# Weights streamed as plain fp32 products in two halves of the PE array, in place of a high/low split, in a gated LRU, pooling and Fourier block on 8 cores

## The chip, the cores and the metric

The kernel runs on all 8 cores of one Trainium2 chip: two dies of four cores. Every core computes 64 of the 512 tokens, and reads every weight matrix from device memory for it. The metric is the device time of the slowest core, in microseconds (us).

## What is computed

One layer of a diffusion block over 512 tokens and 256 context tokens, D_MODEL = 2048, all in fp32. The parts that matter here:

```python
mod = silu_c @ w_ada[l] + b_ada[l]                      # 2048 x 12288
u = _modulate(_rms_norm(x, norm1_g[l]), sh1, sc1)
xa, ya, xb, xc, gl = jnp.split(u @ w_in, [I_YA, I_XB, I_XC, I_G], axis=-1)   # 2048 x 9216
h_f, h_b = _bidir_rglru(xa, ...)                        # conv, 2 gates per head, 2 scans over all tokens
lru_out = ((h_f + h_b) * jax.nn.gelu(ya)) @ w_lru_out   # 1024 x 2048
pool_out = _multiscale_pool(xb, rows, w_pool, pool_scale)
four_out = _fourier_mix(xc, w_fourier)                  # 2-D FFT, then 512 x 2048
merged = g_lru * lru_out + g_pool * pool_out + g_four * four_out
x = x + g1 * (merged @ w_out)                           # 2048 x 2048
gate, up = jnp.split(_modulate(_rms_norm(x, norm2_g), sh2, sc2) @ w_ffn_in, 2, axis=-1)  # 2048 x 11264
x = x + g2 * ((jax.nn.silu(gate) * up) @ w_ffn_out)     # 5632 x 2048
return _rms_norm(x, norm_f_g)
```

The recurrence needs xa of all tokens, and the Fourier mixer needs xc of all tokens; each core computes these two for all tokens, and all else for its own 64.

## The kernel before

**The stream.** The weights arrive in 368 entries in the order of use (`ORDER`). 316 are 1 MiB each (128 partitions x 2048 columns), 52 are 256 KB (512 columns). SP issues them all into a ring: `RING` = 6 buffers of 8 KB a partition, of which the last is cut in four for the small entries until these have passed, and then up to `LATE` = 5 more buffers in regions whose first use is over: two in the input region behind the last wide entry, one in `c_row`, two in the LRU region behind the first out entry. `slots()` gives each entry the buffer that was free first; SP waits until the entry that was in it has been used.

**Three kinds of entries.** A *panel* entry holds four contraction tiles (k) of 512 output columns. The stationary operand is a tile of the core's own activations, 64 tokens, and the weights stream through. The panels: `ada` (8, the columns of shift and scale of the first norm), `xb`, `ya`, `pool`, `gate_pool`, `gate_four`, `four`, `gate_lru`, `lru`, `out`, `ff_gate`, `ff_up`, `down`. A *wide* entry (48, small, L677) holds four tiles of 128 columns of xc or xa: here the weights are stationary and all 768 tokens stream, in high and low halves; 4 entries make a Fourier group or an LRU head. An *ada_v* entry (64) holds a row block of w_ada turned round: DVE multiplies it with the silu of c and sums (L1062).

**The split.** A weight piece of 1024 columns goes to ACT, which copies its high part as fp32r into `w_hi` (L826, a ring of four), then to DVE, which writes the low part in place (L1052), then to PE, which multiplies the stationary operand with both (L671, L672). The stationary operand itself is 128 columns wide: 64 columns of the tokens' high part and 64 of their low part (`u2`, `lru2`, `merged2`, `v2`, `h2`), so the two halves of the result's partitions are two parts of the same sum. Some entries (the third of each ada and gate_lru panel, and those marked n in `MIX`) are multiplied in plain fp32 from where they landed (L659), with no work of ACT and DVE; these are *native*.

**After a panel.** ACT copies the result out of PSUM (L844), PE multiplies it with `pair`, two identity matrices stacked (L712), which turns it and adds its two halves; then ACT or DVE uses the columns. For a head of the recurrence, each of two directions is a chain: PE gates (L747, L748), ACT tanh, decay and square roots (L908 to L931), DVE scan (L1178 to L1187); then own (L1193 to L1198). The first wide entry of a head waits for the convolution of the head before (`conv_done`), since both use the same PSUM bank.

**What sets the order.** `MIX` fixes the order of the 164 entries of the mixer stage. `plan()` walks through the entries with a clock for each engine and assumed costs (`T_HIGH`, `T_LOW`, `T_SPLIT`, `T_NATIVE`, `T_WIDE`), and puts each small task (turn, use, conv, gates, decay, roots, scan, own) at the entry at which its inputs are ready by these clocks, or at the latest at the entry that needs it (`needs`). Each engine then works through its own list in this fixed order. A clock moves on with the entries on which its engine has work:

```python
moved, until = True, clock[eng] + T_STEP
while moved and clock[eng] < until:
    ready = [name for name, (_, before) in pending.items() if name[0] == eng
             and not any(b in pending for b in before) and all(done.get(b, 0) <= clock[eng] + T_SLACK for b in before)]
```

Of the kernel before, what the change touches and what calls it, by code (L numbers as in the profile page):

```python
# [19 lines left out]
F32 = mybir.dt.float32  # L20
F32R = mybir.dt.float32r
# [4 lines left out]
P = 128  # L26
# [22 lines left out]
RING = 6  # L49
ENTRY = 2048  # L50
SMALL = 512
UNIT = 1024
HI_RING = 4

LATE_INPUT, LATE_LRU, LATE_VECTOR = 2, 2, 1
# [6 lines left out]
MIX = "vnnvvnwnnwnnwvmwwvvwvwvwmwvvvvwwvwmvwwvvvmwnwvmmwvmvvwvmvwmwvvmwvvnwmvwvvvwmnwwvmwvvnmwvnvmmwwvnvwwmvvnwvwwvvmnvvwmwwvwwvvvmvmnnnmvwnmvvnwvmwvvvnwnmvmnwvwwvvnmwnvvv"  # L62
# [3 lines left out]
T_HIGH, T_LOW, T_SPLIT, T_NATIVE = 0.95, 1.14, 0.87, 3.4  # L66
# [28 lines left out]
NATIVE = {"ada": (2,), "gate_lru": (2,)}  # L95

# [20 lines left out]

MIX_NATIVE = {entry for entry, kind in zip(entries_of(MIXER), (kind for kind in MIX if kind in "mn")) if kind == "n"}


def native(entry):

    return entry in MIX_NATIVE or (entry[0] == "panel" and entry[2] in NATIVE.get(PANELS[entry[1]][0], ()))


# [5 lines left out]


def units(entry):

    if entry[0] == "ada_v" or native(entry):
        return []
    w = min(UNIT, width(entry))
    return [(a, w) for a in range(0, width(entry), w)]
# [15 lines left out]
SQUARE_STEP, ROOT_STEP, NORM_STEP = 1, 2, 3  # L154
SPREAD_STEP, SILU_STEP = 3, 4
# [5 lines left out]
UNITS_BEFORE, NATIVE_BEFORE, VEC_BEFORE = {}, {}, {}  # L161
_u = _n = _v = 0
for _e in ORDER:
    UNITS_BEFORE[_e], NATIVE_BEFORE[_e], VEC_BEFORE[_e] = _u, _n, _v
    _u += len(units(_e))
    _n += native(_e)
    _v += _e[0] == "ada_v"
# [34 lines left out]
def panel_jobs(p):  # L202
# [18 lines left out]
    if what == "xb":  # L221
        jobs += [(("dve", "pool_sums"), 4.0, [("dve", "use", p)]),
                 (("act", "pool_split"), 0.4, [("dve", "pool_sums")]),
                 (("dve", "pool_split"), 0.4, [("act", "pool_split")])]
    if what == "lru":
        jobs += [(("act", "split", p), 0.4, [("dve", "use", p)]), (("dve", "split", p), 0.4, [("act", "split", p)])]
# [8 lines left out]
def wide_jobs(g):  # L235

    if g < GROUPS:
# [3 lines left out]
                (("pe", "four_tokens", g), 3.4, [("act", "four_channels", g), ("dve", "four_split", g - 1)]),  # L241
                (("act", "four_split", g), 0.3, [("pe", "four_tokens", g)]),
                (("dve", "four_split", g), 0.3, [("act", "four_split", g)])]
    h = g - GROUPS
    jobs = [(("dve", "conv", h), 4.5, [("dve", "scan", h - 2, 1), ("pe", "four_tokens", GROUPS - 1)])]
    for d in range(2):
        before = (h, 0) if d else (h - 1, 1)
        jobs += [(("pe", "gates", h, d), 2.6, [("dve", "conv", h), ("dve", "four_split", GROUPS - 1), ("act", "gates", *before)]),
# [4 lines left out]
    return jobs + [(("dve", "own", h), 2.0, [("dve", "scan", h, 1), ("act", "use", PANEL_AT["ya", h // PT])]),  # L253
                   (("act", "own_split", h), 0.3, [("dve", "own", h)]),
                   (("dve", "own_split", h), 0.3, [("act", "own_split", h)])]


def needs(entry):
# [9 lines left out]
    if what == "pool":  # L268
        before.append(("dve", "pool_split"))
    if what == "four":  # L270
        before.append(("dve", "four_split", GROUPS - 1))
    if what == "lru":
        before += [("dve", "own_split", h) for h in range(HEADS)]
    if what == "out":
        before.append(("dve", "split", PANEL_AT["lru", c]))
# [3 lines left out]
def plan():  # L279
# [26 lines left out]
    for s, entry in enumerate(ORDER):  # L306
# [5 lines left out]
        first = len(unit_high)  # L312
        cost = [w / UNIT for _, w in units(entry)]
        for eng in ("act", "dve", "pe"):
# [12 lines left out]
            for i, w in enumerate(cost):  # L327
                u = first + i
                if eng == "act":
                    free = unit_used[u - HI_RING] if u >= HI_RING else 0  # L330
                    clock["act"] = max(clock["act"], landed, free) + T_HIGH * w
# [1106 lines left out]
```

## Time and profile before

| | us |
|---|---|
| median of 3 runs | 1121.56 (1120.76 to 1123.54) |
| span of the profiled execution, slowest core (core 5) | 1114.4 |
| spans of cores 0 to 7 | 1104.2, 1112.2, 1104.7, 1111.6, 1102.9, 1114.4, 1113.4, 1109.4 |
| PE busy / DVE busy / ACT busy, core 5 | 960.6 / 900.1 / 718.0 |
| bytes moved, core 5 | 356.41 MB, 320 GB/s over the span |
| first product with c_parts, lru, merged, v, h | 11.4, 635.0, 655.7, 720.4, 972.9 |

The span is the time from the first to the last instruction of the core; the time of a run is some 7 us longer (the profiled execution's own time is not given apart from its span). The page's slices show the transfer engines busy nearly everywhere, PE at 7 to 9 tenths and DVE at 7 to 9 tenths. PE's granted clock is full in most slices (mean 0.954 on core 5).

### The profile page before, as it was taken

Reading aid. Unit: us, or ns where it says so; the run is one execution under the profiler, and the core shown is the slowest. Engines: PE = TensorE matmul, PEld = TensorE weight load, DVE = VectorE, ACT = ScalarE, POOL = GpSimd, SP = SyncE. Lnnn points to the kernel's source line nnn. Section 1 sums busy time; section 2 is a strip of 40 time slices with the busy share of each in tenths; the row PEclk is TensorE's granted clock in tenths of the full one; section 3 lists DMA queues with packets and bytes.
Section 4 is the critical chain, followed back from the end, with each engine's and each line's share of the span. In section 5 each row is a group of like instructions: output and inputs, shape, how many; then the busy total and the mean of one; then the engine's idle time right before and its main releaser. Section 6 shows DMA issues by size and latency. Waiting matters only on the chain.

```text
span 1114.4 us, 11229 instructions; the slowest of 8 cores (1102.9 to 1114.4 us)
## 1 busy us (share of the span) xinstructions
PE 960.6 (86%) x3896; PEld 660.5 (59%) x3896; DVE 900.1 (81%) x1011; ACT 718.0 (64%) x903; POOL 0.2 (0%) x4
## 2 busy tenths in 40 slices
PE   5999889989889998989988788799998877877786
PEld 3665547767667766656765566566565555545554
DVE  2487798868889989899887797688998777787886
ACT  5565474333557745687488776587887777766665
POOL 0000000000000000000000000000000000000000
PEclk9999989989899998999899898799999999999998
DMA  9999999999998797999899999899999999999994
GB/s 285 334 294 345 344 321 328 340 337 322 330 296 275 265 293 258 315 308 335 297 301 349 345 336 345 314 296 344 346 337 344 342 344 340 340 348 337 343 341 179
DMA packets 55784, 356.41 MB, mean 320 GB/s; under 512 B 6193, under 2 KB 6449, under 8 KB 14769
## 3 DMA queue, kind: packets, MB, share of 16 engines
q1 hardware_dynamic: 54578, 353.61, 93.4%
q10 hardware_dynamic: 1152, 2.10, 0.6%
q8 instruction: 32, 0.52, 0.2%
q14 instruction: 22, 0.18, 0.1%
HBM read 355.16 MB, written 0.52 MB: 319 GB/s over the span
## 4 chain that ended last, share of the span: by engine, by line
PE 34%; DMA 32%; DVE 21%; ACT 8%; issue 5%; SPq 0%; DVEq 0%; ACTq 0%
DMA w_raw<-in_stream 28%; PE bank L671 8%; DVE w_lo L1052 7%; PE bank L672 6%; PE bank L659 5%; ACT w_hi L826 4%; DVE w_raw L1062 3%; PE bank L698 3%; DMA late_raw<-in_stream 3%; PE bank L699 2%; PE bank L701 2%; DVE late_lo L1052 2%; PE bank L779 1%; PE bank L712 1%; PE bank L747 1%
## 5 line engine op out<-in xcount | busy, mean ns | idle before, releaser
L826 ACT ACTIVATE w_hi<-w_raw 128x1024 fp32r<-128x1024 f32 (+1 forms) x336 | 317.2, 985 | 244.5 <-DMA w_raw<-in_stream 166.6
L1052 DVE TENSOR_TENSOR w_lo<-w_raw,w_hi 128x1024 fp32r<-128x1024 f32 (+1 forms) x336 | 368.8, 1138 | 116.4 <-ACT w_hi L826 115.6
L1052 DVE TENSOR_TENSOR late_lo<-late_raw,w_hi 128x1024 fp32r<-128x1024 f32 x146 | 171.9, 1221 | 39.4 <-ACT w_hi L826 38.9
L671 PE MATMUL bank<-w_hi,v 128*128 128x512 f32 x352 | 157.3, 447 | 36.1 <-DVE w_lo L1052 12.2
L826 ACT ACTIVATE w_hi<-late_raw 128x1024 fp32r<-128x1024 f32 x146 | 146.4, 1052 | 38.9 <-DMA late_raw<-in_stream 34.6
L1062 DVE SCALAR_TENSOR_TENSOR w_raw<-w_raw,c_row 128x2048 f32<-128x2048 f32 x64 | 145.6, 2285 | 18.8 <-DMA w_raw<-in_stream 18.8
L698 PE MATMUL bank<-u_hi,w_hi 128*128 128x512 f32 x320 | 120.5, 377 | 21.0 <-DVE w_lo L1052 13.3
L671 PEld LDWEIGHTS bank<-w_hi,v 128*128 128x128 f32 x352 | 67.2, 191 | 101.5 <-DVE w_lo L1052 37.6
L699 PE MATMUL bank<-u_lo,w_hi 128*128 128x512 f32 x320 | 109.1, 357 | 0.0
L659 PE MATMUL bank<-w_raw,u 128*128 128x512 f32 x208 | 96.0, 609 | 7.2 <-DVE u L1285 5.4
L671 PE MATMUL bank<-w_hi,h 128*128 128x512 f32 x176 | 78.5, 446 | 26.2 <-DVE w_lo L1052 14.9
L701 PE MATMUL bank<-u_hi,w_lo 128*128 128x512 f32 x320 | 93.0, 356 | 0.0
L698 PEld LDWEIGHTS bank<-u_hi,w_hi 128*128 128x128 f32 x320 | 62.8, 196 | 41.3 <-issue 15.9
L672 PE MATMUL bank<-w_lo,v 128*128 128x512 f32 x192 | 75.9, 395 | 0.0
L671 PE MATMUL bank<-w_hi,u 128*128 128x512 f32 x132 | 60.0, 455 | 18.1 <-DVE w_lo L1052 7.3
L712 PEld LDWEIGHTS bank<-const,turned 128*128 128x128 f32 x520 | 68.3, 193 | 10.7 <-issue 5.8
L659 PEld LDWEIGHTS bank<-w_raw,u 128*128 128x128 f32 x208 | 39.8, 195 | 50.0 <-issue 47.0
L699 PEld LDWEIGHTS bank<-u_lo,w_hi 128*128 128x128 f32 x320 | 62.9, 197 | 10.2 <-issue 1.4
L671 PEld LDWEIGHTS bank<-w_hi,h 128*128 128x128 f32 x176 | 33.6, 191 | 59.7 <-DVE w_lo L1052 29.5
L712 PE MATMUL bank<-const,turned 128*128 128x64 f32 x520 | 65.6, 269 | 2.2 <-issue 2.2
L672 PE MATMUL bank<-late_lo,v 128*128 128x512 f32 x160 | 65.0, 406 | 0.0
L844 ACT ACTIVATE turned<-bank 128x512 f32<-128x512 f32 x65 | 38.3, 592 | 32.0 <-PE bank L672 31.3
(193 smaller groups left out, 1317.2 us busy)
## 6 DMA issues: line engine op xcount, KB each, us to landing
w_raw<-in_stream SPq DMA_DIRECT2D x242, 1024.0 KB, 12.7
late_raw<-in_stream SPq DMA_DIRECT2D x74, 1024.0 KB, 25.8
w_raw<-in_small SPq DMA_DIRECT2D x52, 256.0 KB, 9.4
x_all<-in_x_all SPq DMA_DIRECT2D x4, 1536.0 KB, 19.2
gate_w<-in_gate_weights ACTq DMA_DIRECT2D x8, 256.0 KB, 7.6
own_f<-in_x_own SPq DMA_DIRECT2D x1, 512.0 KB, 26.1
x_res<-in_x_own SPq DMA_DIRECT2D x1, 512.0 KB, 13.4
out<-result SPq DMA_DIRECT2D x2, 256.0 KB, 2.1
```

Of the source, the lines that this page charges most:

```text
L659: ins = pe.matmul(bank[:, p % 2, :], rows.bitcast(F32), raw(entry, i * PW, PW), start=k == 0, stop=k == last_k)
L671: pe.matmul(bank[:, p % 2, :], rows, w_hi[:, u % HI_RING, i * PW:i * PW + PW], start=k == 0, stop=False)
L672: ins = pe.matmul(bank[:, p % 2, :], rows, lows(entry, first + i * PW, PW), start=False, stop=k == last_k)
L698: pe.matmul(bank[:, b, 0:z - a], high, u_hi[:, k, a:z], start=k == 0, stop=False)
L699: pe.matmul(bank[:, b, 0:z - a], high, u_lo[:, k, a:z], start=False, stop=False)
L701: ins = pe.matmul(bank[:, b, 0:z - a], low, u_hi[:, k, a:z], start=False, stop=k == KT - 1)
L712: ins = pe.matmul(cols[:, t, :], turned[:, p % 2, t * P:t * P + P], pair, start=True, stop=True)
L747: pe.matmul(bank[:, 6 + g, :], weights, xcv(h)[:, 0:T], start=True, stop=True)
L826: act.activation(w_hi[:, u % HI_RING, 0:w], raw(entry, first, w), ACT.Copy).then_inc(hi_done, 1)
L844: act.activation(turned[:, p % 2, :], bank[:, p % 2, :], ACT.Copy).then_inc(evacuated, 1)
L1052: dve.tensor_tensor(lows(entry, first, w), raw(entry, first, w), w_hi[:, u % HI_RING, 0:w].bitcast(F32), ALU.subtract).then_inc(lo_done, 1)
L1062: dve.scalar_tensor_tensor(src, src, 1.0, c_row[:, :], ALU.mult, ALU.mult, accum_out=mod2[:, a - G1, t:t + 1]).then_inc(ada_v_done, 1)
```

## The change

All panel entries are multiplied in plain fp32 straight from the ring. The stationary operand is now 64 columns, the tokens alone, and a product goes to one half of PSUM's partitions: even contraction tiles to partitions 0 to 63 (the left half of the array's columns), odd ones to 64 to 127. The turn with `pair` adds the halves, as it did. The wide entries keep their split.

```diff
-RING = 6
+RING = 7
-LATE_INPUT, LATE_LRU, LATE_VECTOR = 2, 2, 1
+LATE_INPUT, LATE_LRU, LATE_VECTOR = 6, 2, 1
-T_HIGH, T_LOW, T_SPLIT, T_NATIVE = 0.95, 1.14, 0.87, 3.4
+T_HIGH, T_LOW, T_PANEL = 0.5, 0.6, 2.2
-SQUARE_STEP, ROOT_STEP, NORM_STEP = 1, 2, 3
-SPREAD_STEP, SILU_STEP = 3, 4
+SQUARE_STEPS = {1 + k // 2: (k, k + 1) for k in range(0, KT, 2)}
+SUM_STEP, ROOT_STEP, NORM_STEP = 9, 9, 10
+SPREAD_STEP, SILU_STEP = 10, 11
+X_STEPS = {1 + q: q for q in range(4)}
...
-            elif kind != "ada_v" and eng == "pe":
-                if native(entry):
-                    clock["pe"] = max(clock["pe"], landed) + T_NATIVE
+            elif kind == "panel" and eng == "pe":
+                clock["pe"] = max(clock["pe"], landed) + T_PANEL * width(entry) / ENTRY
...
             def panel(entry):
-                u = UNITS_BEFORE[entry]
-                for first, w in units(entry):
-                    pe.wait_ge(lo_done, u + 1)
-                    for i in range(w // PW):
...
-                        pe.matmul(bank[:, p % 2, :], rows, w_hi[:, u % HI_RING, i * PW:i * PW + PW], start=k == 0, stop=False)
-                        ins = pe.matmul(bank[:, p % 2, :], rows, lows(entry, first + i * PW, PW),
-                                        start=False, stop=k == last_k)
+                has_landed(pe, entry)
+                for i in range(width(entry) // PW):
+                    k = c * KC + i
+                    rows, ready = stationary(p, k)
+                    if i == 0:
+                        pe.wait_ge(*ready)
+                    if what == "pool":
+                        ins = pe.matmul(bank[:, p % 2, :], rows, raw(entry, 0, PW), start=True, stop=True)
+                    else:
+                        half = slice(k % 2 * OWN, k % 2 * OWN + OWN)
+                        ins = pe.matmul(bank[half, p % 2, :], rows, raw(entry, i * PW, PW), start=k < 2, stop=k >= last_k - 1)
+                ins.then_inc(panel_used, 1)
...
-        u2 = place("u2", u2_at, [KT, 2 * OWN], F32R)
+        x_own, own_u = new("x_own", [KT, OWN]), new("own_u", [KT, OWN])
...
-                if entry == ("panel", PANEL_AT["gate_lru", 1], 0):
-                    sp.wait_ge(unit_used, units_through(("wide", GROUPS + HEADS - 1, 3)))
-                    sp.dma_start(x_res[:, :, :], x_own_in).then_inc(res_landed, 16)
```

With the split go all the tasks that halved a stationary operand: `own_input`, `own_split`, `four_split` (its copy out of PSUM stays, as `four_out`), `pool_split`, `split` of lru and ff_up, and the halving of v in `norm2`; the products read `own_u`, `lru_own`, `four_own`, `pooled`, `merged`, `v_f` and `hid` themselves. `x_own` stays in memory, so the second load of the own tokens (`x_res`) goes. The tokens for the norm arrive one quarter ahead of each of entries 1 to 4 instead of all ahead of entry 1, and their squares are summed on PE two tiles ahead of each of entries 1 to 8 instead of all ahead of entry 1. `MIX` keeps the places of all entries; every m becomes n.

**Where the order moves.** The list of ACT around entries 145 to 148, the last wide entry of head 4 and the first of head 5, before: the decay and roots of head 2's second direction (the last names `lt`, `la`, `ld`), then the high parts of entries 145, 146, 147 and 148.

```order
L922 ACTIVATE lt<-la,c_116 128x768
L923 ACTIVATE la<-la,c_116 128x768
L924 ACTIVATE ld<-la 128x768
L930 ACT_TABLE_LOAD
L930 ACTIVATE ld<-ld,quarter 128x768
L931 ACTIVATE lt<-lt 128x768
L826 ACTIVATE w_hi<-w_raw 128x512
L826 ACTIVATE w_hi<-w_raw 128x1024 x2
L844 ACTIVATE turned<-bank 128x512
L826 ACTIVATE w_hi<-w_raw 128x512 x2
```

And now, with the high parts of 145 and 147 first:

```order
L766 ACTIVATE w_hi<-w_raw 128x512 x2
L834 ACT_TABLE_LOAD
L834 ACTIVATE la<-bank,prm 128x512
L834 ACTIVATE la<-bank,prm 128x256
L834 ACTIVATE lb<-bank,prm 128x512
L834 ACTIVATE lb<-bank,prm 128x256
L769 DMA gate_w<-in_gate_weights 128x512
L848 ACTIVATE lt<-la,c_108 128x768
L849 ACTIVATE la<-la,c_108 128x768
L850 ACTIVATE ld<-la 128x768
L856 ACT_TABLE_LOAD
L856 ACTIVATE ld<-ld,quarter 128x768
```

ACT's gates, decay and roots of that direction, which stood ahead of entry 145, now stand behind entry 147, whose product waits for the convolution that follows their scan on DVE. The same holds for the first wide entry of head 6.

The list of ACT at the end of the recurrence, before: decay and roots of head 7's second direction, amid high parts of gate_lru entries and the copies of their panels (`turned`).

```order
L922 ACTIVATE lt<-la,c_116 128x768
L923 ACTIVATE la<-la,c_116 128x768
L924 ACTIVATE ld<-la 128x768
L826 ACTIVATE w_hi<-late_raw_88 128x1024 x2
L930 ACT_TABLE_LOAD
L930 ACTIVATE ld<-ld,quarter 128x768
L931 ACTIVATE lt<-lt 128x768
L844 ACTIVATE turned<-bank 128x512
L826 ACTIVATE w_hi<-w_raw 128x1024 x2
L844 ACTIVATE turned<-bank 128x512
```

Now, with the copies of two panels first, then decay and roots of head 6's second direction and the gates of head 7 (all that follows in the recurrence stands behind these, without a copy between):

```order
L779 ACTIVATE turned<-bank 128x512 x2
L848 ACTIVATE lt<-la,c_108 128x768
L849 ACTIVATE la<-la,c_108 128x768
L850 ACTIVATE ld<-la 128x768
L856 ACT_TABLE_LOAD
L856 ACTIVATE ld<-ld,quarter 128x768
L857 ACTIVATE lt<-lt 128x768
L834 ACT_TABLE_LOAD
L834 ACTIVATE la<-bank,prm 128x512
L834 ACTIVATE la<-bank,prm 128x256
L834 ACTIVATE lb<-bank,prm 128x512
L834 ACTIVATE lb<-bank,prm 128x256
```

The copies of the gate_lru panels have moved ahead, and three half heads stand behind the second copy of this first row.

PE's list at the gates of head 7's second direction, before: the gates and then split products of gate_lru (nine more gate_lru entries stand ahead of the first product with lru).

```order
L747 MATMUL bank<-const,gate_w 128x512
L748 MATMUL bank<-const,gate_w 128x256
L747 MATMUL bank<-const,gate_w 128x512
L748 MATMUL bank<-const,gate_w 128x256
L671 MATMUL bank<-w_hi,u_71 128x512
L672 MATMUL bank<-w_lo,u_71 128x512
L671 MATMUL bank<-w_hi,u_71 128x512
L672 MATMUL bank<-w_lo,u_71 128x512
```

And now, with 64x512 the new form of a panel's product:

```order
L611 MATMUL bank<-w_raw,own_u 64x512 x8
L611 MATMUL bank<-late_raw_88,own_u 64x512 x4
L611 MATMUL bank<-w_raw,own_u 64x512 x8
L649 MATMUL bank<-const,turned 128x64 x4
L684 MATMUL bank<-const,gate_w 128x512
L685 MATMUL bank<-const,gate_w 128x256
L684 MATMUL bank<-const,gate_w 128x512
L685 MATMUL bank<-const,gate_w 128x256
L611 MATMUL bank<-w_raw,lru_own 64x512 x4
L611 MATMUL bank<-late_raw_80,lru_own 64x512 x4
L649 MATMUL bank<-const,turned 128x64 x4
```

The gates have moved from the seventh gate_lru entry to behind the sixteenth and last, next to the first product with lru_own, which needs all eight heads.

## Rows read from the trace of the kernel before

**Rows 1.**** The page, its first line, all cores.
```profile
span 1114.4 us, 11229 instructions; the slowest of 8 cores (1102.9 to 1114.4 us)
```

**Rows 2.**** Windows by stage, core 5: busy us (x), PEclk, DMA share, GB/s.
```profile
0.00:180.00 180.00, 156.03 (x526) 93.95 (x527) 120.13 (x149) 102.81 (x126) 0.20 (x4) 0.95 0.97 322
180.00:460.00 280.00, 253.18 (x1178) 197.17 (x1177) 235.99 (x284) 144.02 (x204) 0.00 (x0) 0.95 0.91 302
460.00:740.00 280.00, 241.03 (x958) 169.31 (x957) 237.25 (x284) 201.27 (x273) 0.00 (x0) 0.91 0.95 324
740.00:860.00 120.00, 111.37 (x451) 71.40 (x449) 108.30 (x103) 96.68 (x112) 0.00 (x0) 1.00 1.00 339
860.00:1080.00 220.00, 175.40 (x693) 112.96 (x692) 174.28 (x168) 152.66 (x169) 0.00 (x0) 0.99 1.00 343
```

**Rows 3.**** Windows of the mixer stage and behind the second norm, core 5.
```profile
136.00:590.00 454.00, 409.76 (x1756) 297.50 (x1755) 391.70 (x477) 263.33 (x375) 0.00 (x0) 0.95 0.92 308
...
720.00:725.00 5.00, 3.85 (x9) 2.58 (x9) 4.26 (x10) 3.57 (x6) 0.00 (x0) 0.50 0.07 29
```

**Rows 4.**** Groups: line engine op out<-in shapes xcount | busy us, mean ns | idle before.
```profile
L1052 DVE TENSOR_TENSOR w_lo<-w_raw,w_hi 128x1024 fp32r<-128x1024 f32 x284 | 334.2, 1221 | 107.3 <-ACT w_hi L826 106.6
...
L826 ACT ACTIVATE w_hi<-w_raw 128x1024 fp32r<-128x1024 f32 x284 | 284.9, 1051 | 184.8 <-DMA w_raw<-in_stream 166.6 <-PE bank L672 9.8 <-PE bank L701 8.0
...
L1062 DVE SCALAR_TENSOR_TENSOR w_raw<-w_raw,c_row 128x2048 f32<-128x2048 f32 x64 | 145.6, 2285 | 18.8 <-DMA w_raw<-in_stream 18.8
...
L1052 DVE TENSOR_TENSOR w_lo<-w_raw,w_hi 128x512 fp32r<-128x512 f32 x52 | 34.8, 685 | 9.1 <-ACT w_hi L826 9.0
```

**Rows 5.**** Windows, lines L659 (PE), then L1052 (DVE), mixer stage.
```profile
136.00:590.00 454.00, 95.85 (x208) 39.80 (x208) 0.95 0.92 308
...
136.00:590.00 454.00, 97.73 (x106) 0.95 0.92 308
```

**Rows 6.**** Timeline: start us, us, engine, line; plain products, then the last split ones.
```profile
44.07 3.59 PE L659 MATMUL bank<-w_raw,c_parts 128*128 128x512 f32 x8
...
1103.87 0.40 PE L672 MATMUL bank<-w_lo,h 128*128 128x512 f32 x1
...
1103.88 0.19 PEld L671 LDWEIGHTS bank<-w_hi,h 128*128 128x128 f32 x1
...
1104.34 0.39 PE L672 MATMUL bank<-w_lo,h 128*128 128x512 f32 x1
```

**Rows 7.**** Timeline, ACT, then DVE: one half head of the recurrence.
```profile
378.48 1.28 ACT L908 ACT_TABLE_LOAD   x1
...
379.77 1.05 ACT L908 ACTIVATE la<-bank,prm 128x512 f32<-128x512 f32 x2
...
381.88 1.03 ACT L922 ACTIVATE lt<-la,c 128x768 f32<-128x768 f32 x1
...
386.87 0.83 ACT L931 ACTIVATE lt<-lt 128x768 f32<-128x768 f32 x1
...
375.16 1.08 DVE L1196 TENSOR_REDUCE lt<-lb 128x64 f32<-128x512 f32 x1
...
391.32 1.28 DVE L1187 TENSOR_TENSOR_SCAN lb<-la,lb 128x512 f32<-128x512 f32 x1
...
394.73 3.49 DVE L1169 SCALAR_TENSOR_TENSOR const<-bank,prm,const 128x510 f32<-128x510 f32 x6
```

**Rows 8.**** Timeline, PE, gates of one half head.
```profile
445.10 1.02 PE L747 MATMUL bank<-const,gate_w 128*128 128x512 f32 x2
...
447.25 0.59 PE L748 MATMUL bank<-const,gate_w 128*128 128x256 f32 x2
```

**Rows 9.**** PE by tile: ns min/median/max, first to last start us.
```profile
L672 PE MATMUL bank<-w_lo,merged x40: 387/394/628, 656.0 to 711.9; 128*128 128x512 f32 x40
...
L671 PE MATMUL bank<-w_hi,v x352: 387/398/796, 720.4 to 971.4; 128*128 128x512 f32 x176
```

**Rows 10.**** Timeline, ACT, high half of the last entry.
```profile
1100.03 2.01 ACT L826 ACTIVATE w_hi<-w_raw 128x1024 fp32r<-128x1024 f32 x2 [0.45 <-DMA w_raw<-in_stream]
```

More of the change, by code:

```diff
@@ L130, in width @@
     return ENTRY
[L133 to L138, printed above, removed]
 def stream_order():
@@ L221, in panel_jobs @@
     if what == "xb":
[L222 to L226, printed above, removed]
+        jobs.append((("dve", "pool_sums"), 4.0, [("dve", "use", p)]))
     return jobs
@@ L268, in needs @@
     if what == "pool":
-        before.append(("dve", "pool_split"))
+        before.append(("dve", "pool_sums"))
     if what == "four":
-        before.append(("dve", "four_split", GROUPS - 1))
+        before.append(("act", "four_out", GROUPS - 1))
     if what == "lru":
-        before += [("dve", "own_split", h) for h in range(HEADS)]
+        before += [("dve", "own", h) for h in range(HEADS)]
     if what == "out":
-        before.append(("dve", "split", PANEL_AT["lru", c]))
+        before.append(("dve", "use", PANEL_AT["lru", c]))
     return before
@@ L311, in plan @@
         landed = dma + T_LANDING
-        first = len(unit_high)
-        cost = [w / UNIT for _, w in units(entry)]
+        u = len(unit_high)
         for eng in ("act", "dve", "pe"):
@@ L371, in plan @@
             add(use, "use", p)
-            if what == "ff_up":
-                add(use + 1, "split", p)
             if (what, j) == ("ada", len(ADA) - 1):
@@ L501, in build @@
         ones = new("ones", [P])
-        cvec = new("cvec", [KT, 2])
         shift1 = new("shift1", [KT, 2])
@@ L646, in panel @@
                 what, j, n = PANELS[p]
-                last_k = {"pool": 1, "four": GROUPS, "lru": HEADS, "down": HT}.get(what, KT) - 1
+                last_k = {"pool": 0, "four": GROUPS - 1, "lru": HEADS - 1, "down": HT - 1}.get(what, KT - 1)
                 if c == 0 and p >= 2:
                     pe.wait_ge(evacuated, p - 1)
-                if native(entry):
-                    has_landed(pe, entry)
-                    for i in range(KC):
-                        k = c * KC + i
-                        rows, ready = stationary(p, k)
-                        if k == 0:
-                            pe.wait_ge(*ready)
-                        ins = pe.matmul(bank[:, p % 2, :], rows.bitcast(F32), raw(entry, i * PW, PW), start=k == 0, stop=k == last_k)
-                    ins.then_inc(native_used, 1)
@@ L773, in task, with squares_sums @@
                     sums(PT * j, PT * j + PT, sum2_done if part == "out" else sum_f_done)
-            def squares_sums():
-                for k in range(KT):
+            def squares_sums(ks):
+                for k in ks:
                     pe.wait_ge(squared, k + 1)
@@ L1037, in _ @@
                     input_high(entry[2])
-                if entry and units(entry):
+                if entry and entry[0] == "wide":
                     high(entry)
@@ L1212, in norm2 @@
                 link(dve.reciprocal(r2[:, :], r2[:, :]))
-                def normed_quarter(q):
+                for q in range(4):
                     tiles = slice(PT * q, PT * q + PT)
@@ L1335, in _ @@
                     ada_v(entry)
-                elif entry and units(entry):
+                elif entry and entry[0] == "wide":
                     low(entry)
```

314 lines of the change are left out of this document (109 added, 205 removed).

## The prediction, made before the changed kernel had run

> **What bounds the kernel now.** I read the spans of the cores first, then the windows by stage, the groups of instructions, and last the timeline at the places where a queue waits. The profiled execution spans 1114.4 us on its slowest core [rows 1]; the median of the runs is 1121.56 us, so some 7.2 us lie outside the span. My sum starts from the span and adds these 7.2 us unchanged.
>
> The windows [rows 2] show the transfer engines busy 97% of the first 180 us, 91% to 460, 95% to 740 and 100% from there on, at 339 to 343 GB/s. Every core reads all weights, 353.6 MB on the main queue. So the kernel is a stream, and an edit of an engine's work is worth only the time in which it lets the stream stand still. That time is 180 x 0.03 + 280 x 0.09 + 280 x 0.05 = 5.4 + 25.2 + 14.0 = **44.6 us**. It is the most that more regular engines can give back. About 7 us of it stand around the second norm (7% busy in 720 to 725 [rows 3]), some 36 us in the mixer stage, 136 to 590 us (92% of 454 us [rows 3]).
>
> In that stage PE is busy 409.8 us and DVE 391.7 us of 454 [rows 3]; a stage of 308 GB/s x 454 us = 140 MB would take 409 us at 342 GB/s. Both engines stood at the stream's own limit, and each works in a fixed order, so any wait of the one reaches the ring of six buffers. From 740 on the engines have room: a 1 MiB entry takes 1.049 MB / 342 GB/s = 3.07 us to arrive, and the split entries there keep pace.
>
> **The change, part by part.**
>
> *Splitting goes away.* 430 high/low pieces of 1024 columns go: on DVE 1.22 us each and on ACT 1.05 us [rows 4], so 525 us of DVE and some 450 us of ACT. After 740 us this lies beside the stream and is worth nothing. In the mixer stage the low halves took 97.7 us of DVE [rows 5], of which the 52 pieces of 512 columns, 34.8 us [rows 4], stay: 63 us go, which leaves 392 - 63 = 329 us for a stream of 409. DVE stops being a bound there. The small splits of the stationary operands (u2, lru2, merged2, v2, h2) go too; they lie beside other work but at the norm and the tail.
>
> *PE's price of a panel entry.* A split product starts every 0.235 us (two of them from 1103.87 to 1104.34 [rows 6]) and an entry has eight: 1.88 us. The plain form already in the kernel took 3.59 us for four products of eight records, 3.41 when entries follow each other, since the last record runs 0.18 us past the next start [rows 6]. No row shows two halves of the array at work together, so I bound it: 1.7 us if even and odd tiles overlap fully (half of 3.41), 3.6 if not at all. Each product is two passes of about 0.43 us; in order, the second pass of an even tile and the first of an odd tile can run side by side, so each further product adds 0.43 us. I take 1.9 us, the full overlap plus one weight load of 0.19 us [rows 6] for the start. The weight loads in these rows begin while a matmul with the same rows of the array is running (1103.88, inside the matmul of 1103.87), which speaks for overlap in the new form. "TensorE: Matmul & The Clock Gate" of the Trainium skill, in Part 3 (The mechanism), says that a weight load overlaps running matmuls only where its row group differs. By that rule both halves, which share their rows, would take turns, and the entry would cost 3.4 us or more; the rows disagree with its "only" for whole-array loads.
>
> *PE in the mixer stage.* The 26 plain entries there (208 records) cost 95.9 us [rows 5], some 27 split ones 27 x 1.88 = 51. They become 53 x 1.9 = 101, so PE goes from 410 to 364 us, 89% of the stream's 409. The wide products stay as they are, in high and low halves.
>
> *The planner's order.* It is recomputed with new costs, and this takes part of the gain back. In two places a wide entry (the first of heads 5 and 6) now waits behind a recurrence step which used to be done earlier. Its price from [rows 7]: table load and tanh of the gates to the end of the square roots, 378.48 to 387.70 = 9.2 us; the scan step, which ends at 392.60, 4.9; the convolution, 3.5 for its last six operations and some 1.3 for the first two, 4.8; so 19 us, and 21 at the second, where one more scan comes first. The own part (four operations, some 2.7 us, of which the reduction is 1.08 [rows 7]) and a row product of 2.3 us [rows 4] follow before a buffer is free, so 24 to 26 us. The ring of seven (six big buffers, one cut in four) covers 6 x 3.07 plus one to three small ones, 19 to 21 us. With some 2 us for a new issue to arrive, 6 and 9 us are left: **15 us idle** against 36 now.
>
> *The end of the recurrence.* In the stretch of gate_lru panels ACT has no splits by which the planner's clock for it moves on, so the last steps are all put at the first lru entry, where PE waits for all heads. The copy of a panel (0.6 us) waits for the turn after the last gate_lru entry. Behind it stand one half head from its decay on (381.88 to 392.60 [rows 7] = 10.7 us), own 2.7, gates of head 7 3.4, PE's second gates 2.7 (445.10 to 447.84 [rows 8]), their tanh without a table load 2.1, two more halves of 10.7 us, and own 2.7: **46 us** in which PE stands. The buffers free by then are 14 (seven and six of the input region, one of the c row), 14 x 3.07 = 43 us. Counted from the arrival of the last gate_lru entry, PE frees one after 3 + 46 + 2 us, and the stream stands for about **10 us**. PE then has 24 x 1.9 + turns, sums and four waits for merged (about 1 us each), 66 us, plus 7.5 for the norm (8.5 now, 711.9 to 720.4 [rows 9], less the split of v), against 24 x 3.07 = 74 us of stream: it holds its backlog of some 13 entries to the second norm, no more. With two buffers more from there (16), the present loss of 7 us at the norm is not repeated.
>
> *FFN and down.* 132 entries ran from 720.4 to 1104.7 us [rows 6, 9]. PE needs 132 x 1.9 + 26 turns of about 1 = 277 us of some 384. Cover: 107 us. Nothing is gained or lost; this cover is gone only from (384 - 26) / 132 = 2.7 us per entry.
>
> *Start.* Tokens arrive in four steps between the weights, and the squares are spread over eight entries, which removes PE's block of 24 us; seven buffers carry the reciprocal of 5.4 us. I leave 2 of the 5.4 us idle. The products now wait for one DVE step and no split of own_u, which the ring covers anyway.
>
> *x_res.* The second load of the own tokens goes: 128 x 1024 fp32, 0.52 MB at 342 GB/s, **-1.5 us**.
>
> *Tail.* After the last entry had landed (1100.03), splitting and products took until 1104.73, 4.7 us [rows 6, 10]; now four products, 1.9 us, and some 0.4 until the last has drained: **-2.4 us**. The chain behind it (turn, residual, squares, norm, store) stays.
>
> *Sum.* Idle stream 44.6 goes to 2 + 15 + 10 = 27: -17.6. With -1.5 and -2.4 it is -21.5 us: 1114.4 + 7.2 - 21.5 = **1100 us**. Cores differ by 11.5 us in span [rows 1], and the slowest decides; I leave that as it is. Bounds: no idle at all would be 1121.6 - 44.6 - 3.9 = 1073; the present idle, 1118.
>
> **The rivals.**
>
> *A, serial halves.* The two halves take turns, at 3.41 us or more per entry. For it: no row shows them together, and the page's rule named above. Against it: the loads that overlap. FFN and down would take 132 x 3.41 + 30 = 480 instead of 384, +96; the 40 entries before them, 36 of them split now, +1.5 us each less some waits that go, +40; the mixer stage, with 27 x 1.53 = 41 us more on PE but no splits, +10: 1121.6 + 146 - 4 = **1264 us**, slower. It decides above 2.7 us per entry.
>
> *B, half an overlap, on top of the late recurrence.* At 2.5 us an entry, FFN still hides it, but the stage before it does not: 24 entries behind the 46 us wait cost 14 us more, the mixer's PE goes to 397 of 409 us and gives about 12 us of new idle: **1126 us**, slower by a little. For it: exposed weight loads of 0.19 us, two per product, would add 1.5 us to an entry.
>
> *C, the waits are covered.* DVE has 80 us of slack and may reach the two wide entries with its own work ahead, so that the 15 us and 10 us shrink to about 11 in sum: **1086 us**. For it: the 7 us at the norm show that the ring hides a wait of 8.5 us but for its last part. Against it: the places are in ACT's order, which no slack moves.
>
> **How the numbers follow.** My forecast (1100, itself between 1090 and 1114) gets 0.50, C 0.25, B 0.15, A 0.10. A measurement of this kernel tells some 0.3% from no change, so "same" is 1118.2 to 1124.9. Faster: all of C, 0.95 of the forecast, a fifth of B: 0.25 + 0.475 + 0.03 = 0.755, say 0.75. Same: 0.08, from B and the forecast's edge. Slower: A and 0.07 of B, 0.17. The range leaves out A, the upper part of B and a little below C: 1080 to 1124.
>
> **What the profile after would show.** Right: L611 records of the even and the odd tile overlapping, an entry in 1.7 to 2.1 us; DMA share 100% from 740 on; dips near the first wide entries of heads 5 and 6 and one of about 10 us before the first lru product, after a wait of PE of some 45 us on DVE's own step; no dip at the second norm; 2 us less from the last landing to the end. Wrong: an entry over 2.7 us (A), PE out of idle time in the mixer stage (B), no dips at all (C), or a stream that at 100% busy moves fewer than 340 GB/s, which nothing here foresees.

## The result, and the profile after

The changed kernel takes 1137.3 us (median of four runs, 1133.1 to 1143.7) against 1122.6 us before, on the same chip: a ratio of 1.0119 (95% interval 1.0096 to 1.0143). It is slower by 1.2%; 1100 us was forecast, and the range ended at 1124. A few executions fall into a slower state, with a lower granted clock on one die; all ratios here leave those out, among them one of these four runs (1143.7 us) and one of the three of experiment 4 (1552.1 us).

The windows by stage come first, for core 6, the slowest (columns as in [rows 2]: start and end, length, busy us of PE, its weight loads, DVE, ACT and POOL, granted clock, DMA share, GB/s), behind the page's span line:

```profile
span 1134.7 us, 9878 instructions; the slowest of 8 cores (1116.2 to 1134.7 us)
```
```profile
0.00:180.00 180.00, 142.24 (x533) 59.57 (x534) 62.93 (x105) 52.28 (x74) 0.20 (x4) 0.89 0.98 321
180.00:460.00 280.00, 241.71 (x1170) 172.26 (x1171) 189.91 (x227) 91.92 (x140) 0.00 (x0) 0.93 0.91 305
460.00:740.00 280.00, 191.26 (x827) 96.26 (x824) 120.08 (x160) 113.25 (x174) 0.00 (x0) 0.82 0.85 291
740.00:860.00 120.00, 115.63 (x471) 44.89 (x472) 7.93 (x23) 13.00 (x23) 0.00 (x0) 0.79 1.00 336
860.00:1080.00 220.00, 162.73 (x742) 55.31 (x738) 5.52 (x17) 11.50 (x22) 0.00 (x0) 0.99 1.00 339
...
136.00:590.00 454.00, 374.91 (x1735) 247.42 (x1735) 315.04 (x393) 191.10 (x285) 0.00 (x0) 0.89 0.89 299
```

PE, DVE and ACT all do less than in [rows 2, 3], and the transfer engines stand longer. Before, the share was 0.97, 0.91 and 0.95 up to 740 us; now it is 0.98, 0.91 and 0.85. From 740 on both are at 1.00, before at 339 and 343 GB/s, now at 336 and 339. So the loss is again idle stream, and finer windows say where it lies:

```profile
300.00:430.00 130.00, 109.63 (x550) 75.47 (x548) 98.96 (x122) 68.15 (x96) 0.00 (x0) 0.96 0.91 304
430.00:460.00 30.00, 26.95 (x134) 20.29 (x136) 18.30 (x23) 0.91 (x2) 0.00 (x0) 0.88 0.60 216
460.00:520.00 60.00, 37.92 (x170) 22.30 (x167) 34.70 (x42) 34.32 (x51) 0.00 (x0) 0.80 0.70 236
520.00:650.00 130.00, 96.14 (x417) 49.37 (x417) 67.30 (x87) 54.61 (x80) 0.00 (x0) 0.89 0.95 325
650.00:700.00 50.00, 21.46 (x90) 8.49 (x90) 12.14 (x14) 21.10 (x37) 0.00 (x0) 0.71 0.64 236
```

Length times (1 - share) gives 12 us up to 430, 12 to 460, 18 to 520, 6 to 650 and 18 to 700; with 4 us in the first 180 that is **70 us**, against 44.6 before. The sum of the prediction holds with it: 1114.4 - 44.6 + 70 - 3.9 (x_res and tail) = 1135.9, and the span is 1134.7. The rate at 100% busy is 1% lower than before, which is some 3 us of the 340 from 740 to 1080. The prediction named a rate under 340 GB/s there as a sign of being wrong; it is a small one, and no run follows it up.

The place at the first wide entry of head 6. Two scans, a convolution and head 3's own part stand in one block of DVE's list. Lines of PE, ACT and DVE, in order of time:

```profile
441.34 0.59 PE L685 MATMUL bank<-const,gate_w 128*128 128x256 f32 x2
...
459.07 0.60 ACT L779 ACTIVATE turned<-bank 128x512 f32<-128x512 f32 x1 [33.66 <-PE bank L611]
...
467.70 2.29 DVE L973 SCALAR_TENSOR_TENSOR w_raw<-w_raw,c_row 128x2048 f32<-128x2048 f32 x1 [19.22 <-DMA w_raw<-in_stream]
...
468.07 0.83 ACT L857 ACTIVATE lt<-lt 128x768 f32<-128x768 f32 x1
...
470.52 0.95 DVE L1075 SCALAR_TENSOR_TENSOR lb<-lb,const 128x768 f32<-128x768 f32 x1
...
481.25 0.96 DVE L1075 SCALAR_TENSOR_TENSOR lb<-lb,const 128x768 f32<-128x768 f32 x1 [5.87 <-ACT lt L857]
...
487.31 3.49 DVE L1066 SCALAR_TENSOR_TENSOR const<-bank,prm,const 128x510 f32<-128x510 f32 x6
...
490.90 0.77 PE L635 MATMUL bank<-u_hi,w_hi 128*128 128x512 f32 x1 [22.08 <-DVE const L1066]
...
499.78 1.94 PE L611 MATMUL bank<-w_raw,own_u 128*64 128x512 f32 x8
```

What to see: PE's gates were done at 441.9, but ACT took them up only behind a panel's copy (L779), which waited 33.7 us for that panel's last product. ACT's gates, decay and roots follow at 459.7 to 468.9, so they begin some 18 us behind PE's. DVE meanwhile waited 19 us for a weight that came late, because the stream had stood; its first scan starts at 470.5, 1.6 us behind the end of ACT's roots, so the weight alone did not hold it. PE waits 22.1 us, until the convolution ends at 490.8. Then PE does wide products and gates, and the panel entry whose buffer SP needs comes only at 499.8. The waits of SP between 400 and 520 us (total, times, longest) show the queue held for 31 us by this product:

```profile
SPq L563 <- PE bank L611: 57.5, 10, 31.3
```

The end of the recurrence, in PE's timeline:

```profile
627.63 1.94 PE L611 MATMUL bank<-w_raw,own_u 128*64 128x512 f32 x8 [1.10 <-DMA w_raw<-in_stream]
629.50 1.10 PE L649 MATMUL bank<-const,turned 128*128 128x64 f32 x8
646.82 2.04 PE L684 MATMUL bank<-const,gate_w 128*128 128x512 f32 x2 [16.21 <-ACT lb L834]
...
678.57 3.68 PE L611 MATMUL bank<-w_raw,lru_own 128*64 128x512 f32 x8 [26.30 <-DVE lru_own L1095]
```

From 630.6 to 678.6 PE does only the gates of one direction. Two of their products took 2.0 us where [rows 8] have 1.02, and the panel entry after the wait took 3.68 us where the one at 627.63 took 1.94. The granted clock was 0.50, the lower of the two levels (1.2 GHz, against 2.4 GHz), in both stretches, after PE had stood for 16 and 26 us:

```profile
640.00:650.00 10.00, 3.19 (x5) 1.85 (x6) 4.47 (x6) 2.00 (x4) 0.00 (x0) 0.50 1.01 353
...
670.00:680.00 10.00, 1.43 (x4) 0.60 (x6) 7.38 (x9) 2.99 (x7) 0.00 (x0) 0.50 0.00 0
```

### The profile page after: what moved, and what is told of

Read it like the earlier page. It is cut to its first block, busy times and chain, and to the rows that moved or that the text cites. A ratio compares the mean times of both kernels' runs of the same rounds, so it can differ in the third digit from the quotient of the medians.

```text
span 1134.7 us, 9878 instructions; the slowest of 8 cores (1116.2 to 1134.7 us)
## 1 busy us (share of the span) xinstructions
PE 890.3 (78%) x3896; PEld 440.2 (39%) x3896; DVE 390.8 (34%) x544; ACT 285.8 (25%) x439; POOL 0.2 (0%) x4
## 4 chain that ended last, share of the span: by engine, by line
PE 43%; DMA 40%; DVE 9%; issue 4%; ACT 2%; SPq 1%; DVEq 0%; ACTq 0%
PE bank L611 23%; DMA w_raw<-in_stream 23%; DMA late_raw<-in_stream 14%; PE bank L635 4%; PE bank L649 4%; PE bank L636 4%; PE bank L638 4%; DMA w_raw<-in_small 3%; DVE w_raw L973 2%; PE bank L684 2%; PE bank L685 1%; DVE lb L1084 1%; DVE lb L1077 1%; PE bank L716 1%; DVE lb L1075 1%
## 5 line engine op out<-in xcount | busy, mean ns | idle before, releaser
L779 ACT ACTIVATE turned<-bank 128x512 f32<-128x512 f32 x65 | 38.7, 596 | 540.9 <-PE bank L611 460.4
L611 PE MATMUL bank<-w_raw,own_u 128*64 128x512 f32 x424 | 106.4, 635 | 13.3 <-DMA w_raw<-in_stream 9.1
L611 PE MATMUL bank<-late_raw,v_f 128*64 128x512 f32 x384 | 99.0, 654 | 20.7 <-DMA late_raw<-in_stream 10.5
L611 PE MATMUL bank<-w_raw,v_f 128*64 128x512 f32 x320 | 84.1, 663 | 11.2 <-DMA w_raw<-in_stream 8.2
L611 PE MATMUL bank<-w_raw,c_cols 128*64 128x512 f32 x256 | 69.3, 681 | 23.4 <-DMA w_raw<-in_stream 20.8
L611 PE MATMUL bank<-late_raw,hid 128*64 128x512 f32 x208 | 51.9, 621 | 22.9 <-DMA late_raw<-in_stream 20.3
L766 ACT ACTIVATE w_hi<-w_raw 128x512 fp32r<-128x512 f32 x48 | 30.0, 627 | 152.4 <-DMA w_raw<-in_small 152.4
L611 PEld LDWEIGHTS bank<-late_raw,v_f 128*64 128x64 f32 x384 | 28.3, 147 | 83.6 <-issue 57.5
L638 PEld LDWEIGHTS bank<-u_hi,w_lo 128*128 128x128 f32 x320 | 55.3, 203 | 3.1
L611 PEld LDWEIGHTS bank<-w_raw,own_u 128*64 128x64 f32 x424 | 28.5, 143 | 68.1 <-issue 53.5
L611 PE MATMUL bank<-w_raw,hid 128*64 128x512 f32 x144 | 34.9, 605 | 15.6 <-DMA w_raw<-in_stream 14.0
```

The lines of the kernel that those rows point to most:

```text
L611: ins = pe.matmul(bank[half, p % 2, :], rows, raw(entry, i * PW, PW), start=k < 2, stop=k >= last_k - 1)
L638: ins = pe.matmul(bank[:, b, 0:z - a], low, u_hi[:, k, a:z], start=False, stop=k == KT - 1)
L766: act.activation(w_hi[:, u % HI_RING, :], raw(entry, 0, SMALL), ACT.Copy).then_inc(hi_done, 1)
L779: act.activation(turned[:, p % 2, :], bank[:, p % 2, :], ACT.Copy).then_inc(evacuated, 1)
```

## The experiments

Runs 1 to 4 were made on a second chip, 5 to 8 on a third, 9 and 10 on a fourth. The kernel before takes 1130 to 1132 us on these three, not 1122, so each run is given by its ratio to the kernel before on its own chip. The changed kernel, run again on the third, has the same ratio as on the first, 1.0119 (1.0100 to 1.0138).

**1. Spread the recurrence again.** In the planner the clocks of ACT and DVE moved on only at entries on which these engines work. Two lines let them move on with every panel entry that arrives:

```diff
+            if kind == "panel" and eng != "pe":
+                clock[eng] = max(clock[eng], landed)
             if kind == "panel" and eng == "pe" and (what, j, c) == ("xb", 0, 0):
```

> The changed kernel, whose planner also lets ACT's and DVE's clock move on with the arrival of each panel entry, so that the recurrence steps are spread again (at most one step of ACT and one of DVE at the first wide entry of heads 5 and 6; only the last half head stands at the first lru entry). Theory 1, the late order is what made the change slower: the stream stands about 71 us in the changed kernel (some 25 + 42 of it between 180 and 740 us); the three places of 15, 17 and 18 us go, so the idle falls to about 20 us and the time from 1137 to about 1087 us (1080 to 1100), with no DMA slice under 0.8 near those places. Theory 2, the order is only where the loss shows and the cause is the rate (a lower granted clock, 0.90 to 0.94 against 0.95 to 0.97, and memory shared by two cores): the time stays above 1125 us. Theory 3, plain panel products hold PE so that it has no time in the mixer stage: dips move elsewhere, time 1110 to 1125 us.

Measured: 1112.4 us, ratio 0.9849 (0.9824 to 0.9874). So 1.2% slower became 1.5% faster, with no product, load or buffer changed. Its windows (core 6):

```profile
430.00:460.00 30.00, 30.00 (x138) 22.12 (x138) 17.54 (x19) 14.44 (x23) 0.00 (x0) 0.81 0.95 317
460.00:520.00 60.00, 48.45 (x205) 28.78 (x202) 35.51 (x42) 28.01 (x39) 0.00 (x0) 0.82 0.88 291
...
590.00:740.00 150.00, 122.72 (x568) 50.67 (x568) 32.94 (x63) 39.58 (x67) 0.00 (x0) 0.92 1.00 341
```

The idle of the three places falls from 48 to 9 us. Theory 2 (rate, not order) is out: the clock is no higher (0.91 to 0.92) and the time went. But 1112 is not 1087 (1095 for a chip on which before takes 1130): some 32 us of idle are left between 180 and 740, most of it between 300 and 430 and in 520 to 590 (17 and 6 us, by shares of 0.87 and 0.91), with PE busy 123 of 130 and 64 of 70 us. Theory 3 has a part.

**2. The tail alone.** The same two lines with `PANELS[p] in TAIL` added to the condition.

> The same edit of the planner, but for the gate_lru and lru panels alone: the order of the mixer stage is that of the changed kernel, entry for entry; only the serial chain at the first lru entry is cut from five half-head pieces to one scan, 46 us of waiting to about 20. Theory 1: the ring of 14 free buffers covers 20 us, the 18 us of idle stream between 660 and 690 us go and nothing comes in their place: about 1119 us (1114 to 1124). Theory 2: the idle returns later or the time is unchanged, over 1130 us.

Measured: 1127.7 us, ratio 0.9981 (0.9970 to 0.9993), 15.6 us less than the changed kernel (1.0119 - 0.9981 = 0.0138 of 1130). The share from 590 to 740 is 1.00. The end cost some 16 us, as its idle of 18 says, and nothing came in its place. The mixer's two places and the rest of experiment 1 are the other 15, half of the 30 us of idle that stood at these two places.

**3. The late order in the kernel before.** Its planner's clocks no longer move on with the splits of the mixer's panel entries; only the tasks' places change.

```diff
-                    clock["act"] = max(clock["act"], landed, free) + T_HIGH * w
-                    unit_high.append(clock["act"])
+                    split = max(clock["act"], landed, free) + T_HIGH * w
+                    if kind == "wide" or what not in ("pool", "four", "gate_pool", "gate_four", "xb", "ya"):
+                        clock["act"] = split
+                    unit_high.append(split)
```

(and the same for DVE)

> The kernel before, split products and all, with a planner whose clocks of ACT and DVE do not move on with the splits of the mixer's panel entries. Its recurrence steps then stand in the mixer stage as in the changed kernel (two gates, two scans and the convolution at the first wide entry of heads 5 and 6), and three pieces stand at the first lru entry. Theory 1, the order alone costs this: 15 to 35 us in the mixer and up to 10 at the end, so 1142 to 1165 us against 1122. Theory 2, the order costs nothing: 1118 to 1126 us.

Measured: 1200.0 us, ratio 1.0619 (1.0597 to 1.0641), over both theories. PE waits 23.9 us for a convolution and 26.9 us for the last head (line, releaser: total, times, longest):

```profile
PE bank L674 <- DVE lru L1276: 26.9, 1, 26.9
...
PE bank L701 <- DVE const L1172: 23.9, 1, 23.9
```

The stream stands 40 us around 700 alone. So a late order is enough to make a kernel slower with no plain product added. It costs this kernel more than it costs the changed one, and it is not the same order entry for entry; fewer buffers at that point and the splits that queue behind the same chain are the reasons I would look at, but no run parts them.

**4. One half of the array.** Every panel product writes to the left half; the turn contracts 64 rows.

```diff
-                        half = slice(k % 2 * OWN, k % 2 * OWN + OWN)
-                        ins = pe.matmul(bank[half, p % 2, :], rows, raw(entry, i * PW, PW), start=k < 2, stop=k >= last_k - 1)
+                        ins = pe.matmul(bank[0:OWN, p % 2, :], rows, raw(entry, i * PW, PW), start=k == 0, stop=k == last_k)
```

> The changed kernel with every panel product in the left half of the array (the turn then contracts over 64 rows), so that no two products can run side by side. It measures what the two halves are worth. Theory 1 (my forecast's own view: halves overlap, an entry in 1.94 us): the entry goes back to 3.4 to 3.6 us, FFN and down take about 96 us more than the stream, and the whole is 1240 to 1290 us. Theory 2 (the entry is short because a 64-column load is short, not because the halves overlap): the entry stays near 2 us and the time near 1137 us.

Measured: 1381.9 us, ratio 1.2222 (1.2198 to 1.2247). First the changed kernel's entry and two of its weight loads, then two entries of this one back to back (x16) and a single one (x8), in PE's timeline:

```profile
1001.16 1.94 PE L611 MATMUL bank<-late_raw,hid 128*64 128x512 f32 x8 [1.15 <-DMA late_raw<-in_stream]
...
1001.64 0.14 PEld L611 LDWEIGHTS bank<-late_raw,hid 128*64 128x64 f32 x2 [0.29 <-issue]
```
```profile
1051.67 7.08 PE L610 MATMUL bank<-w_raw,v_f 128*64 128x512 f32 x16
1058.59 3.60 PE L610 MATMUL bank<-late_raw,v_f 128*64 128x512 f32 x8
```

1.94 us against 3.60 (3.5 in a row) for the same eight records, all at the full granted clock (0.99 to 1.00). Two halves do overlap, and nearly in full; theory 2 is out. The total is above what I wrote because PE then bounds the stages ahead of FFN as well (DMA share 0.80 in the first 136 us and 0.79 in the mixer stage), which the FFN sum left out.

**5 and 6. Both kernels again, on the third chip.**

> The kernel before, unchanged, on the chip of the next three runs, for its own profile. On the second chip the granted clock was 0.90 to 0.92 in all split-free kernels with the stream saturated and 0.905 in the kernel before with the late order; here the question is whether that is the kernel or the chip. If it is the chip, before is granted 0.90 to 0.92 here too and stands idle more than on the first chip (some 50 us of stream against 44.6). If it is the kernel (two halves at work), before is granted 0.95 to 0.97 and its idle stream is 45 us.

> The changed kernel, unchanged, so that the next two stand beside it on one chip: ratio 1.012 to before, 1135 to 1145 us, with three stretches of idle stream (two in the mixer stage, one at the first lru product) of 15 to 20 us each.

Measured: 1130.2 us (ratio 0.9994, 0.9979 to 1.0009) and 1143.5 us. The granted clock is both chip and kernel: 0.918 to 0.936 for the kernel before (0.954 to 0.969 on the first chip), 0.882 to 0.903 for the changed one beside it. The idle of before up to 740, from its slices of 10 us, is 51 us here against 49 on the first chip. The eight us between the chips are thus not all in idle stream, and I leave them.

**7. Fill the gaps.** The planner now puts a step before the next arrival if at least half of it fits, instead of one behind each entry.

```diff
+            arrive = max(landed, clock["pe"]) if eng == "pe" else landed
+            while clock[eng] < arrive:
+                start = {name: max([clock[eng]] + [done.get(b, 0) for b in before]) for name, (_, before) in pending.items()
+                         if name[0] == eng and not any(b in pending for b in before)}
+                name = min(start, key=start.get, default=None)
+                if name is None or start[name] + pending[name][0] * FILL > arrive:
+                    break
+                tasks[eng][s - 1].append(name[1:])
...
```

> The changed kernel with a planner that puts a recurrence step of ACT or DVE (or a turn or gate product of PE) before the arrival of the next entry wherever it fits in the gap, instead of one step behind each entry; same order of the stream. The two mixer places and the end should vanish as in the first experiment, and a convolution should be done before its wide entry asks for it: theory 1 (order alone) 1080 to 1095 us. Theory 3 (after the order is mended PE is the bound of the mixer stage, since it is granted 0.81 when it is busy without a break): it gains little on the first experiment, 1100 to 1112 us.

Measured: 1101.0 us, ratio 0.9745 (0.9729 to 0.9762). It lies at the edge of what theory 3 allows (1100 to 1112) and above theory 1 (1080 to 1095). From 430 on the stream flows (0.96 to 1.00); what is left stands at 300 to 430 (core 4):

```profile
300.00:430.00 130.00, 126.14 (x573) 85.48 (x572) 104.96 (x130) 75.89 (x109) 0.00 (x0) 0.87 0.85 292
```

PE is busy 126 of 130 us there. In this stretch it has too much at once.

**8. A new order of the stream.** As 7, with the mixer's string of panel (n), wide (w) and vector (v) entries laid out anew, so that wide entries come more evenly, and with the planner's costs set nearer to the trace (3.07 us per MiB, 1.95 per panel entry, 4.9 per wide one).

```diff
-MIX = "vnnvvnwnnwnnwvnwwvvwvwvwnwvvvvwwvwnvwwvvvnwnwvnnwvnvvwvnvwnwvvnwvvnwnvwvvvwnnwwvnwvvnnwvnvnnwwvnvwwnvvnwvwwvvnnvvwnwwvwwvvvnvnnnnnvwnnvvnwvnwvvvnwnnvnnwvwwvvnnwnvvv"
+MIX = "vnnvvnwnnwnnwwnnwvvvwvnvwwvnvwwvnwnwvvwvvwvwvwvvwwvwvnnvwnvnwvwwvvwvvnvvnwvvnnnwvwvnnnwvnnvnvwnvnwwwvvvvvnnwvwvnnvnwwvvnvvnnnwvwnvwnvwvvnvnwnwvvnnvwnvwnvnnwnvwvvwnw"
```

> As the run before, and the stream's own order in the mixer stage (the string of panel, wide and vector entries) is laid out anew so that wide entries, which cost PE 4.3 to 4.8 us for a quarter of the bytes, stand no longer in clusters of four. Theory 1 and 3 agree that this takes idle away if clusters drain the ring: 1075 to 1090 us, 10 to 20 us under the run before. If it equals the run before, what idle is left is a lack of PE time in sum and not its clusters.

Measured: **1079.1 us**, ratio 0.9557 (0.9537 to 0.9577): 51 us under the kernel before and 64 under the changed one, all three on one chip. Core 3:

```profile
300.00:430.00 130.00, 124.57 (x543) 81.17 (x544) 109.97 (x130) 69.42 (x101) 0.00 (x0) 0.86 1.00 339
...
136.00:590.00 454.00, 427.29 (x1860) 271.06 (x1862) 333.03 (x414) 213.12 (x314) 0.00 (x0) 0.86 0.99 334
```

The same stretch that idled at 0.85 with PE busy 126 us runs at 1.00 with PE busy 125. PE has enough time for the mixer stage even at a clock of 0.86, if the work comes in another order. Order of the stream and costs were changed together here, and no run parts them; so that the evenness of the wide entries is what helped is argued, not shown.

**9 and 10. Help for the kernel before.** Experiment 7's planner in the kernel before; then its own planner with a stream order and costs laid out anew as in 8, and with 35 instead of 27 split entries in the mixer stage. The new planner and a new order together, as experiment 8 has them, were not run for this kernel.

> The kernel before with the gap-filling planner of the seventh run, nothing else: what the plain products themselves are worth once both kernels have the same planner. Theory 1 (the change's engine work is a gain, its order was the loss): this stays within 10 us of 1130, since here DVE and PE are both near the stream's own time and the steps stood well already; the split-free kernel with the same planner then beats it by 20 us or more (1101). If it reaches 1101 too, the planner made the whole gain and the plain products are worth nothing.

> The kernel before with its own planner and a stream order of its own laid out anew in the same way as the eighth run's (35 split and 17 plain panel entries in the mixer stage). Theory 1: PE and DVE have no room (429 and 379 us busy of 454), so a better order takes back only part of the 51 us of idle stream: 1105 to 1122 us. If it comes to 1080 like the split-free kernel with a new order (1079), the plain products bring nothing that order alone does not.

Measured: 1136.4 us, ratio 1.0064 (1.0032 to 1.0096), and 1128.8 us, ratio 0.9981 (0.9952 to 1.0009). Neither helps it, and the second is above the 1105 to 1122 us that its theory 1 expected. With the new order DVE is busy 404 of 454 us and PE 402 (mixer stage, core 6, share 0.94):

```profile
136.00:590.00 454.00, 401.53 (x1758) 297.20 (x1756) 403.73 (x484) 275.31 (x385) 0.00 (x0) 0.95 0.94 306
```

So with one and the same planner the change is worth 3.2% (1.0064 against 0.9745), some 36 us; against the kernel before with its own planner it is 2.6%. That is the whole change, with its larger ring and its spread start; no run has the plain products alone. The likely reason why a new order helps the changed kernel only is the room on DVE, 333 us busy in experiment 8 against 404 here (PE is busier there, 427 us against 402); no run shows it by itself.

## Why the prediction was wrong

It went by the sum 44.6 us of idle stream before, 27 after. The after value is 70.

- **The planner's order: right place, wrong size.** It named both mixer places and the one at the first lru entry, and all three are there. It priced them at 6, 9 and 10 us; they stood 12, 18 and 18. That is 23 of the 43 us. In the mixer the step that failed is the time until a buffer is free.
  - The second place: PE's wait was right, 22.1 us (21 forecast). But the prediction took DVE's own part and a row product, some 5 us behind the convolution, for what frees the buffer. The queue waited for a panel product behind PE's wide products and gates, 11 us behind the convolution: 33 us from the start of PE's wait, not 26. The cover was 18 us, not 19 to 21.
  - The first place: the chain took the 19 us that were forecast, of which PE waited 14.4, and still 12 us stood. 7 of them fall into 450 to 460 (row below), where PE was at work for 10 of 10 us, first with wide products, and the queue waited 10.7 us for a panel product behind these. The second place then began with ACT and DVE behind.
  - The end: PE's wait was 48 us, 46 forecast; here it was the cover, 43 us forecast, that was too long by some 8 (the forecast's own terms, 3 + 46 + 2 - 43, give 8 us of idle, put down as 10). In 650 to 660 the core drew 397 GB/s where 342 was reckoned, so that a ring counted in bytes lasts less time. That, and one buffer's issue, may be the difference; no run tested it.

```profile
450.00:460.00 10.00, 10.00 (x54) 6.14 (x54) 0.00 (x0) 0.91 (x2) 0.00 (x0) 1.00 0.30 115
```

- **PE's room in the mixer: the step that failed outright.** "PE goes from 410 to 364 us, 89% of the stream's" was taken to mean no idle but at the two places. Some 18 us stood elsewhere (12 from 300 to 430, 6 from 520 to 650). PE's sum was low too: 375 us for 136 MB, 2.76 us per MB where 2.60 was forecast. The sum put no price on the clock: the stage was granted 0.95 before and 0.89 after. By these two an estimate is 2.60 x 0.95 / 0.89 = 2.78, so the clock can be most of it; it is rough, as the means take in stretches in which PE stood. Nor does the clock explain the 12 us from 300 to 430, where 0.96 was granted. A sum says nothing of clusters: in experiments 7 and 8 the idle from 300 to 430 goes, at the same busy time, with another order of the stream and other costs.
- **Price of a panel entry: right at the full clock.** 1.9 us forecast, 1.94 measured, 3.60 in one half; but 2.28 to 2.34 us at a granted clock of 0.81 and 3.68 at 0.50, which the prediction left out. Rival A is out. "TensorE: Matmul & The Clock Gate" of the Trainium skill says in Part 3 (The mechanism) that a weight load overlaps running matmuls only where the row group differs. Both halves here have the same rows, and loads of the entry at 1001.16 start at 1001.64, while its products run. That and 1.94 against 3.60 us disagree with the "only"; the measurement decides.
- **Rival B**, slower through a PE without room on top of the late recurrence, had the right sign, and with 1126 it was nearest to the result. Its mechanism was right in part. It reckoned PE at 397 of 409 us in the mixer stage, 2.84 us per MB, and 2.76 was measured, nearer to it than to the forecast. But no overlap was lost: at the full clock an entry took 1.94 us, not 2.5.
- **FFN, down, second norm: right.** Share 1.00 from 700 us on, no dip at the norm; PE worked off its backlog until 860 (115.6 of 120 us) and the cover was never used up.
- **Start and tail: right within 2 us.** Some 4 us idle in the first 180 (2 forecast). The last entry's products took 1.94 us from its arrival (2.3 forecast).
- **The size of the lever.** Experiment 1 alone turns the sign. The chances gave slower 0.17, since I priced the late order at 25 us of idle, against the 45 of before. It was 48, and with the 18 us elsewhere no gain was left.

## What to carry to other kernels

When work is removed from an engine, look at what its busy time did for the schedule: here a planner told the time by it, and without that work the rest was placed at the last moment. Price a wait up to the product that frees the buffer the queue needs, not only to its own end, and against the state of the ring when it begins, not against a full one. Do not read a busy sum of 89% as room: look at the stretches in which the engine is at 100%. And judge a change with an order made for it, and give the old kernel the same help. Here a new planner and a new order took the changed kernel from 1.2% slower to 4.4% faster, while the kernel before gained nothing from either alone.

## What the runs showed of the chip beyond that

The granted clock did not go by die. In the changed kernel, from 780 to 820 us, cores 0 to 3 and 6 and 7 have PE busy 40 of 40 us and are granted 0.81; cores 4 and 5, on the same die as 6 and 7, are granted 1.00 with PE busy 38.6 and 33.5 us. The rows are of cores 4, 5 and 6:

```profile
780.00:820.00 40.00, 38.63 (x194) 15.08 (x190) 1.27 (x3) 3.75 (x7) 0.00 (x0) 1.00 1.00 336
...
780.00:820.00 40.00, 33.49 (x162) 12.29 (x158) 0.84 (x2) 3.16 (x6) 0.00 (x0) 1.00 1.00 336
...
780.00:820.00 40.00, 40.00 (x166) 15.05 (x164) 0.84 (x2) 3.16 (x6) 0.00 (x0) 0.81 1.00 332
```

Part of this is circular, as a core at 0.81 needs longer for the same products (166 records against 194). Experiment 4 has PE busy 448 to 450 of 450 us on all eight cores, with products in one half, and is granted 0.99 to 1.00 (cores 0 and 1):

```profile
880.00:1330.00 450.00, 450.00 (x1198) 157.82 (x1197) 8.48 (x26) 22.98 (x42) 0.00 (x0) 1.00 0.79 268
...
880.00:1330.00 450.00, 450.00 (x1192) 157.37 (x1191) 8.49 (x26) 23.03 (x42) 0.00 (x0) 1.00 0.79 271
```

What makes the difference no run here parts. The price in the timeline is a panel entry of 2.33 us instead of 1.94 (experiment 1, where 460 to 520 us are granted 0.82):

```profile
465.56 2.33 PE L613 MATMUL bank<-w_raw,own_u 128*64 128x512 f32 x8
```

"TensorE: Matmul & The Clock Gate" of the Trainium skill, in the note on the peak-current limiter in Part 1, describes a limiter that takes a whole die to 13/16 of the clock, 0.81, once a third core of that die runs dense matmuls. The level agrees with the rows. That it takes the whole die does not: cores 4 and 5 kept 1.00 beside 6 and 7. And eight cores with unbroken matmuls in half of the array kept 0.99 to 1.00 too.
